# An inverse root in the attention of a two-layer diffusion step: square root and reciprocal, or logarithm and exponential

**Profiler page.** One profiled execution on the slowest core, in us unless ns is written; L12 is line 12 of the kernel. 1 busy time (PEld: TensorE's weight loads), 2 busy tenths in 40 slices (PEclk: granted clock), 3 DMA queues, 4 the chain that ended last, 5 costly groups with the idle time before them and its releaser, 6 DMA issues.

```text
span 1250.2 us, 18857 instructions
## 1 busy us (share of the span) xinstructions
PE 1199.7 (96%) x6887; PEld 790.3 (63%) x6888; DVE 687.7 (55%) x1409; ACT 404.3 (32%) x774; POOL 185.3 (15%) x179
## 2 busy tenths in 40 slices
PE   5999999999999999999999999999999999999996
PEld 3444555455544788888876555556664468888884
DVE  3185978465436633333334878786663663333336
ACT  4100213445444222332334002145644431332333
POOL 4000001250300012222210000034110001222220
PEclk9999999999999999999999999999999999999999
DMA  9983330696381649889987000111007165999985
GB/s 326 329 358 144 67 128 1 208 332 236 103 321 68 246 143 351 265 234 337 312 218 219 1 5 1 61 58 78 1 1 286 68 222 164 335 335 325 321 230 185
DMA packets 142075, 238.28 MB, mean 191 GB/s; under 512 B 23266, under 2 KB 106176, under 8 KB 136896
## 3 DMA queue, kind: packets, MB, share of 16 engines
q1 hardware_dynamic: 123936, 186.70, 43.8%
q0 software_dynamic: 11200, 27.69, 9.7%
q10 hardware_dynamic: 6880, 23.09, 4.8%
HBM read 215.06 MB, written 30.77 MB: 197 GB/s over the span
## 4 chain that ended last, share of the span: by engine, by line
PE 86%; DVE 5%; DMA 3%; SPq 2%; issue 2%; ACT 2%; ACTq 0%; POOLq 0%; DVEq 0%
PE ps L1454 52%; PE ps L1717 11%; PE ps L1686 4%; PE ps L1710 3%; PE ps L1480 3%; PE ps L1863 3%; PE ps L1701 2%; DMA region_h<-in_w_ada 1%; PE ps L1903 1%; SPq L471 1%; PE ps L1590 1%; SPq L435 1%; DVE region_h L935 1%; PE ps L1687 1%; DMA region_conv<-h_rows,token_col 1%
## 5 line engine op out<-in xcount | busy, mean ns | idle before, releaser
L1079 DVE SCALAR_TENSOR_TENSOR region_bc<-region_conv,vecs,region_bc 128x655 f32<-128x655 f32 x240 | 202.0, 903 | 0.9
L1454 PEld LDWEIGHTS ps<-region_conv,region_weights 128*128 128x128 f32 x1088 | 124.0, 192 | 10.1 <-issue 7.2
L1454 PEld LDWEIGHTS ps<-region_conv,region_oq 128*128 128x128 f32 x1088 | 124.2, 192 | 8.1 <-issue 8.1
L1454 PE MATMUL ps<-region_conv,region_weights 128*128 128x128 f32 x1088 | 124.4, 275 | 2.5 <-DVE region_conv L1409 2.5
L935 DVE TENSOR_TENSOR region_proj<-ps,region_proj 128x128 f32<-128x128 f32 (+2 forms) x72 | 22.0, 306 | 189.6 <-ACT region_proj L906 159.5
L1454 PE MATMUL ps<-region_conv,region_oq 128*128 128x128 f32 x1088 | 124.2, 275 | 0.0
L1454 PE MATMUL ps<-region_h,region_weights 128*128 128x128 f32 (+1 forms) x432 | 105.5, 405 | 0.0
L906 ACT ACTIVATE region_proj<-ps 128x128 f32<-128x128 f32 x68 | 18.9, 277 | 252.5 <-PE ps L1454 252.5
L1454 PE MATMUL ps<-region_oq 128*128 128x512 f32 (+2 forms) x304 | 94.2, 471 | 2.7 <-issue 2.1
L670 POOL DMA_INDIRECT region_conv<-h_rows,token_col x36 | 37.9, 1053 | 394.1 <-issue 227.9
L1454 PEld LDWEIGHTS ps<-region_h,region_weights 128*128 128x128 f32 x432 | 63.0, 191 | 46.2 <-issue 46.2
(11 more groups left out here) (268 smaller groups left out, 1752.5 us busy)
## 6 DMA issues: line engine op xcount, KB each, us to landing
region_h<-in_w_ada SPq DMA_DIRECT2D x24, 1024.0 KB, 5.0
region_oq<-in_w_ada SPq DMA_DIRECT2D x16, 1024.0 KB, 9.5
region_weights<-in_w_gate SPq DMA_DIRECT2D x16, 1024.0 KB
region_weights<-in_w_up SPq DMA_DIRECT2D x16, 1024.0 KB
region_weights<-in_w_down SPq DMA_DIRECT2D x16, 1024.0 KB
region_oq<-in_w_gate SPq DMA_DIRECT2D x16, 1024.0 KB
region_oq<-in_w_up SPq DMA_DIRECT2D x16, 1024.0 KB
region_oq<-in_w_down SPq DMA_DIRECT2D x16, 1024.0 KB
```

The costliest lines, as they stand in the source:

```text
L1079: ins = nc.vector.scalar_tensor_tensor(acc[:, ct, :], zpad[:, ct, j:j + CONV_OUT], w, acc[:, ct, :], ALU.mult, ALU.add)
L1454: ins = nc.tensor.matmul(out, lhs(k), rhs(k), start=(k == 0), stop=(k == n - 1))
```

**Starting point.**

| | before |
|---|---|
| median of 3 runs | 1254.29 us (1251.28 to 1256.53) |
| profiled execution, its own time | 1252.05 us |
| its span | 1250.2 us |
| TensorE / VectorE / ScalarE / GpSimd busy | 96% / 55% / 32% / 15% |
| mean granted TensorE clock | 0.995 |
| ScalarE's table loads on the exponential's line (L811) | 2, 1283 ns each |
| VectorE's scaling of one unit (L1168), min / median / max | 552 / 554 / 1720 ns |
| reciprocals of the norm (L1199) | 8, median 1168 ns |

**Task.**

```python
def layernorm(x, g, b):
    xf = x.astype(jnp.float32)
    mu = jnp.mean(xf, axis=-1, keepdims=True)
    var = jnp.mean(jnp.square(xf - mu), axis=-1, keepdims=True)
    return ((xf - mu) * lax.rsqrt(var + EPS) * g + b).astype(x.dtype)

def conv_module(u, conv_w, conv_b, ln_g, ln_b):
    ...
    return jax.nn.silu(layernorm(z, ln_g, ln_b))
```

**Modification.** The square root and the reciprocal, 1/sqrt(v), become exp(-0.5 ln v), both on ScalarE, in place of ScalarE's root and VectorE's four reciprocals. The table set named in the code is loaded at the beginning of the attention of each layer, in place of an exponential on a dummy value. The second result's semaphore is now raised by ScalarE. In the last layer, sixteen transposes of TensorE whose results nobody reads, and the wait before them, are taken out.

```diff
                 act.wait_ge(ckv_out, 32 * (l + 1))
-                nc.scalar.activation(stat[:, 63:64], eps_t[:, 0:1], ACT.Exp)
+                nc.scalar.preload_act_table_set("natural_log_exp_and_others")
                 exponential(0)
                 for i in range(UNITS):
...
                     if i == LN_ROOT:
                         act.wait_ge(ln_var, 2 * (l + 1))
-                        nc.scalar.activation(ln_rstd, ln_rstd, ACT.Sqrt, scale=1.0 / CONV_C, bias=eps_t[:, 0:1]).then_inc(ln_sqrt, 1)
+                        step(nc.scalar.activation(ln_rstd, ln_rstd, ACT.Ln, scale=1.0 / CONV_C, bias=eps_t[:, 0:1]))
+                        nc.scalar.activation(ln_rstd, ln_rstd, ACT.Exp, scale=-0.5).then_inc(ln_rstd_ready, 1)
...
-                def norm_conv(i):
-                    if LN_INVERSE <= i < LN_INVERSE + 4:
-
-                        dve.wait_ge(ln_sqrt, l + 1)
-                        a = (i - LN_INVERSE) * 164
-                        b = min(a + 164, CONV_OUT)
-                        step(nc.vector.reciprocal(ln_rstd[:, a:b], ln_rstd[:, a:b]))
-                        if b == CONV_OUT:
-                            dve.sem_inc(ln_rstd_ready, 1)
-
...
-                    norm_conv(i)
...
                 for i in range(UNITS):
-                    if i == LN_ROOT + 2 and l + 1 == DEPTH:
-
-                        pe.wait_ge(ln_var, 2 * (l + 1))
-                        keep_clock(KEEP_ROOT, ps[:, 7, 0:P])
                     if i + 2 < UNITS:
                         score(i + 2)
```

More of the change, by code:

```diff
@@ L53 @@
 CONV_EARLY, CONV_QKV = (14, 16, 16, 10), (8, 8, 8, 5)
-LN_MEAN, LN_VAR, LN_ROOT, LN_INVERSE = 1, 7, 22, 24
+LN_MEAN, LN_VAR, LN_ROOT = 1, 7, 22
 ZPAD = 3 * PAD + TOK
@@ L78 @@
 N_CONST = C_BASE + TILES
-KEEP_ROOT = 16
 KEEP_TURN = 8
@@ L322, in hybrid_step_kernel @@
         prob_scaled = sem("prob_scaled")
-        conv_step, ln_summed, ln_mean, ln_squared, ln_var, ln_sqrt, ln_rstd_ready, ln_done, conv_silu = (
-            sem("conv_step"), sem("ln_summed"), sem("ln_mean"), sem("ln_squared"), sem("ln_var"), sem("ln_sqrt"),
+        conv_step, ln_summed, ln_mean, ln_squared, ln_var, ln_rstd_ready, ln_done, conv_silu = (
+            sem("conv_step"), sem("ln_summed"), sem("ln_mean"), sem("ln_squared"), sem("ln_var"),
             sem("ln_rstd_ready"), sem("ln_done"), sem("conv_silu"))
@@ L1455, in product, with keep_clock @@
                 return ins
-            def keep_clock(n, out=None):
+            def keep_clock(n):
                 for _ in range(n):
-                    nc.tensor.transpose(unread if out is None else out, ident, ident)
+                    nc.tensor.transpose(unread, ident, ident)
             pe.wait_ge(ident_loaded, 16)
```

**Forecast.** Layer 1's path was taken to run through ScalarE's loads and root, layer 0's through TensorE and a transfer. Gains of 1.7 and 0.4 us less 0.3 lost gave about -1.8 us: 1252.5 us, range 1249.5 to 1255.5.

**Outcome.** The edit hardly moved the run time (-0.35%).

| | before | after |
|---|---|---|
| median (6 runs each) | 1254.3 us (1251.28 to 1256.53) | 1249.91 us (1248.54 to 1251.54) |
| ratio, 95% interval | | 0.9965 [0.9948, 0.9982] |
| profiled execution / its span | 1252.05 / 1250.2 us | 1249.22 / 1247.4 us |
| VectorE / ScalarE busy | 687.7 / 404.3 us | 677.1 / 400.0 us |
| mean granted TensorE clock | 0.995 | 0.994 |

The gain is 4.4 us, between 2.3 and 6.5 us by the interval.

What follows compares the result with a forecast made beforehand.

Steps and rivals of the forecast that it cites:

- The loads: Layer 1, ScalarE's block after unit 22: removing two table loads (2.57 us) less one added pass (0.84) returns 1.7 us.
- the added exponential: One added ScalarE pass over the same 655 columns in each layer, taken at about 0.84 us.
- The way to slower that was feared: Logarithm and exponential share no table: four ScalarE passes, 4.3 us for 3.4, collision twice per layer; about 1257 us.
- The reciprocals: Layer 1: VectorE without its four reciprocals of about 1.17 us gives perhaps 0.4 us more, an estimate.
- The collision: GpSimd's four multiplications, beginning about 10 us earlier, slow a VectorE scale (1.70 for 0.55 us); in layer 1 only moves.
- The transposes: Layer 1: TensorE's sixteen transposes, 1.97 us, only fill its wait for ScalarE's next exponential.
- Layer 0: TensorE covers the shorter ScalarE block, gain 0; the collision now meets busy TensorE, perhaps 0.3 us lost.
- The clock: TensorE's clock should stay, for its wait shrinks to well under a microsecond.

**Why the prediction was right about the place and too small about the size.**

The forecast was 1252.5 us, a gain of 1.8 us within half a per cent; measured were 1249.91 us, a gain of 4.4 us (2.3 to 6.5). The time lies inside the range given (1249.5 to 1255.5), by 0.4 us, which it owes to the width of the range; the forecast gain lies outside the measured interval.

**The main cause** of the gain is that layer 1's attention lost 3.84 us between the exponentials of its units 23 and 32 (27.98 to 24.14 us), of which 3.69 us reached the start of TensorE's output projection. On the exponentials it splits in three. The ScalarE block without its two table loads gave 2.05 us (5.98 to 3.93 us from unit 23's exponential to unit 24's). The rest gave 1.79 us (22.00 to 20.21 us), by the reciprocals' own time, about 1.1 us, and by the better moment at which GpSimd starts, about 0.7 us; these two are differences between variants, and hold if the collision with GpSimd cost as much before as with the reciprocals put back. A fourth part doesn't show on the exponentials: without the sixteen transposes whose results nobody reads, TensorE came to the projection 1.07 us sooner. The remaining 0.7 us of the 4.4 lie within the spread of the runs.

**The loads, forecast 1.7 us: mechanism right, size nearly.** With the two loads alone put back, the step from unit 23 to 24 grew by 2.70 us, so they were on the path in full. The forecast took the added exponential at 0.84 us; it cost 0.65 us (6.63 us with the loads put back, less 5.98 before), as it lasts 0.75 us and the next instruction begins 0.66 us after it. The Trainium skill, ScalarE: Activation LUTs, section Table sets: the hidden batching unit, says that the logarithm and the exponential share one set and need one load; the trace agrees, with no load inside the loop after the change, where the set is named. The same page, section What ACT_TABLE_LOAD costs, counts about 2.66 us for a switch with a drain; here a switch cost 1.35 us (2.70 for two), and the measurement decides. The way to slower that was feared, loads around both functions, came true in part without the naming: the two loads then stood ahead of logarithm and exponential, and the step was 0.65 us longer than before (6.63 us for 5.98), where about 0.9 us had been feared.

**The reciprocals, forecast "perhaps 0.4 us": too small.** They were judged by a few units that ran "a little slower". In fact VectorE and ScalarE wait for each other in every unit: the exponential for VectorE's maximum, and VectorE only 0.76 to 0.95 us for the exponential. A reciprocal of 1.17 us doesn't fit into that. With the reciprocals put back and GpSimd's multiplications left out, the stretch from unit 24 to 32 took 20.80 us for 19.35: 1.45 us for four (1.06 us at the projection). Before, the first of them ran while ScalarE was still loading its table, so about 1.1 us is the share that the change removed (22.00 - 19.35 - 1.56).

**The collision, forecast "in layer 1 this collision only moves": this step failed.** It moved, and shrank from about 1.56 us (measured with the reciprocals put back, with and without the multiplications) to 0.86 us (measured in the changed kernel, with and without them). Before, the last reciprocal both released GpSimd and freed VectorE for its next scale, so the two began 0.21 us apart and the scale had to sit out nearly a whole multiplication: 1.70 us for 0.55. After, ScalarE releases GpSimd, and the scale comes 0.93 us later and lasts 1.00 us. In the kernel before, the changed one and four variants the first scale ends 1.9 us after GpSimd's first multiplication begins, whether it began 0.09, 0.21 or 0.93 us into it (1.83, 1.70, 1.00 us). With GpSimd merely held until unit 27's exponential, and nothing else changed, 0.84 us of the gain was lost again (0.69 us at the projection). The Trainium skill, SBUF — State Buffer, section Who interferes with whom, describes this as an exclusive lock on a port pair: of a GpSimd operation and a VectorE operation in a two-port mode (a scale by a scalar can be one), whichever comes second waits until the first is done. The durations here agree roughly: a quarter of GpSimd's 6.19 us is 1.55 us, and the scale ended about 0.36 us behind that, less than its 0.55 us alone.

**The transposes, forecast as filler and left out of the sum: right before the change, wrong after it.** In the kernel before they filled TensorE's wait to the end: they ended at 906.74 us, and the scores behind them began at 906.77 us, right after the exponential that they needed (905.83 to 906.62 us). In the changed kernel that wait is gone. With the sixteen (1.97 us) put back alone the exponentials took 24.15 us for 24.14, but TensorE began the output projection 1.07 us later (26.39 us after the exponential of unit 23, for 25.32). Taking them out was part of the gain.

**Layer 0, forecast 0 for the block and 0.3 us lost to the collision: right that nothing is won.** The projection began 0.14 us later (331.17 to 331.31 us), since TensorE is busy with the next layer's modulation and one transfer of 6 us ends the wait.

**The clock, forecast to stay:** 0.995 before and 0.994 after in the two profiled executions. In single executions it moved more: 0.992 to 0.994 in six of the changed kernel, 0.989 to 0.994 in the later sixteen of the kernel before. Whether the change has a part in that isn't shown.

**What stays open.** The two profiled executions differ by 2.8 us and the medians by 4.4. What moves single executions is seen in part. In the changed kernel's profile TensorE waited 1.5 us for gathers inside the last expert stage (191.1 us for 189.6). In four variants the same stage took 191.7 to 192.1 us without such waits, at a granted clock of 0.91 for 1.00 in its beginning. Among the sixteen executions of the kernel before, those at a mean granted clock of 0.989 and 0.990 took 1256.18 to 1258.52 us and those at 0.992 took 1252.83 to 1255.45 us, though one at 0.993 took 1257.52 us. Why the gathers come late and why the clock falls in one execution and not in another was not tried. So the stretch shows where the gain was made, and the whole time can't confirm its parts: with the reciprocals alone put back the program still gained 2.1 to 6.7 us on the kernel before, for 1.69 us in the stretch.

**What to carry to other kernels.**

When work leaves an engine that is mostly idle, look at the gap that the work stood in: a piece longer than the wait beside it costs time even at 55% busy. And when a change hands the release of a GpSimd operation from VectorE to another engine, it also moves the moment at which the two meet: here a multiplication that started just before VectorE's next scale was the worst neighbour (1.83 us for 0.55). A difference of a few microseconds in a kernel whose runs spread as much is best read from the one stretch that the change touches, and at its end on every engine that carries it on: here the exponentials showed nothing of 1.07 us that TensorE lost.

**What the runs showed of the hardware.**

A VectorE scale of 128x640 fp32 took 0.55 us alone and 0.96 to 1.83 us beside a running GpSimd multiplication, by how far that multiplication had come when the scale began. A reload of ScalarE's table lengthened the chain by 1.35 us, hardly more than its own 1.28 us. A ScalarE pass over 655 columns right behind another one cost 0.65 us of the path, less than its duration of 0.75 us.
